# A hybrid decoder layer on eight cores: another order of work on ScalarE and VectorE at the start, and the last output tile handled in quarters

## The chip, the cores and the metric

The kernel runs on the 8 cores of one Trainium2 chip. Each core computes one of the 8 batch elements, with no exchange between cores. The metric is the device time of the slowest core in microseconds. A core has TensorE (PE), VectorE (DVE), ScalarE (ACT), GpSimd (POOL) and SyncE (SP), which run their own instruction streams and wait for each other on semaphores; DMAs are issued here by SyncE, ScalarE and GpSimd.

## The reference

One pre-norm layer and a final norm, for x of 2048 tokens by 2048 channels for each core:

```python
mod = jax.nn.silu(c) @ w_ada[l] + b_ada[l]
shift, scale, gate = jnp.split(mod, 3, axis=-1)
h = _rmsnorm(x, norm_gain[l]) * (1.0 + scale[:, None, :]) + shift[:, None, :]
proj = jnp.einsum('bsd,de->bse', h, w_in[l])          # 9 parts of 2048 columns
a_u, a_v, a_z, b_q, b_k, b_v, b_z, g_a, g_b = jnp.split(proj, SPLIT_POINTS, axis=-1)
y_a = _gmlp_branch(gelu(a_u), gelu(a_v), a_z, ...)     # causal 128x128 mixing
y_b = _diff_attn_branch(b_q, b_k, b_v, b_z, lam, ...)  # 8 heads, two softmax maps each
m = sigmoid(g_a) * (y_a @ w_branch_a[l]) + sigmoid(g_b) * (y_b @ w_branch_b[l])
x = x + gate[:, None, :] * (m @ w_out[l])
return _rmsnorm(x, final_norm_gain)
```

## The kernel before

The tokens are 16 tiles of 128 or 4 blocks of 512, the channels 16 chunks of 128. The normed input is kept transposed in SBUF as `hT` (4 blocks, 16 chunks). The stages follow each other: h and the keys of heads 0 to 3 together, then attention by heads with the projections of the next head between, then the gMLP branch, the remaining merge gates, the merge, and the output projection with the final norm.

**The start.** For each tile of x, SyncE loads it (`load_x`, L449), ScalarE squares it with a row sum (`square`, L1034), VectorE makes the mean (L1252), GpSimd the power -1/2 (L602), VectorE scales the tile to bf16 (`scale_x`, L1255). TensorE transposes four 128x128 parts at a time (`quad(n)`, L755, n = 16 x block + chunk) into one of three PSUM banks in turn, so that quad n waits until piece n-3 is evacuated. Pieces with even n are evacuated by VectorE (`h_even`, L1267), odd ones by ScalarE (`h_odd`, L1046), both with the factor of the adaLN scale. The adaLN shift is added later, into `hT` (`shift_h`, L1281).

The adaLN vectors come from 32 pieces of `w_ada` of 1 MB each, 16 for the scale and then 16 for the shift (P = 16 to 31). SyncE loads a piece (`load_ada`, L456) as soon as its buffer is free: piece P waits for the cast of piece P-4, and pieces 16 to 19, which lie over the tiles of x, for `scale_x` of tiles 12 to 15. VectorE casts even pieces (`cast`, L1262), ScalarE odd ones (`cast`, L1041), each into one of two bf16 buffers, so that cast P waits for the sums of piece P-2. TensorE makes the sums of one piece in 16 matmuls of one column (`ada(P)`, L743). A quarter of the shift is ready after four pieces (`shift_quarter`, L1325, which holds one more cast).

The projections are groups of 16 matmuls of 512 columns (`project(n)`, L794 and L791; the first twelve partly in `k_tile`, L769). Groups 0 to 31 are keys: by four, block 0 of heads 0 and 1, block 0 of heads 2 and 3, blocks 1 of both, blocks 2 and 3 of heads 0 and 1, blocks 2 and 3 of heads 2 and 3. Groups 32 to 47 are Q of head 0 and two gate channels, for each of the four blocks; they read the shifted `hT`. Up to group 47 four PSUM banks are used in turn, so that group n waits for the evacuation of group n-4, which ScalarE does (`evac`, L1106 for heads 0 and 1, L1100 with a store from ScalarE's own queue at L1102 for heads 2 and 3). Within groups 12 to 19 a `quad` stands after every fourth matmul, 32 to 47 in groups 12 to 15 and 48 to 63 in groups 16 to 19. `ADA_AT` (L179) tells after which groups the sums of the next shift piece stand:

```python
ADA_AT = {14: 1, 15: 1, 16: 1, 17: 1, 18: 1, 19: 2, **{n: 1 for n in range(20, 29)}}
```

The weights of the groups lie in two slabs (`ring`). The columns of Q and G of head 0 (QG 0) are loaded by GpSimd in two halves (L404, L405) when group 23, the last reader of that slab, has ended; group 32 waits for both. The next slab, V and Z of head 0, is loaded in the same way after group 31.

**The end.** For the 12 last output tiles TensorE makes four groups of 16 matmuls (L1007), one for each quarter cb of 512 columns. VectorE multiplies by the gate (`gated`, L1486), GpSimd adds the quarter to the tile of x (`residual`, L717), ScalarE squares the whole tile with a row sum (L1244) when its four quarters are added, VectorE makes the mean (L1491), GpSimd the power (L722), VectorE scales and multiplies by the gain (L1494), SyncE stores 1 MB (L576) and at the end waits for all stores.

## Time and profile before

| what | us |
|---|---|
| time, median of 2 runs | 3143.39 (3143.12 to 3143.65) |
| the profiled execution, its own time | 3140.66 |
| its span on the slowest core, first to last instruction | 3139.1 |
| spans of the 8 cores | 3128.4 to 3139.1 |
| TensorE busy | 2970.3 (95%) |
| VectorE, ScalarE, GpSimd busy | 1348.3, 999.1, 925.1 |
| mean granted TensorE clock, slowest core | 0.989 |

All times of the rows below are microseconds from the start of the span of the slowest core (core 0). The duration of matmuls overlaps with the next one, so their starts are what to read; in a row of the timeline the time in brackets is how long the engine stood before, and what is taken to have released it. Where the engine named had long been done, another thing was waited for.

### The profile page before, as it was taken

Reading aid. Unit: us, or ns where it says so; the run is one execution under the profiler, and the core shown is the slowest. Engines: PE = TensorE matmul, PEld = TensorE weight load, DVE = VectorE, ACT = ScalarE, POOL = GpSimd, SP = SyncE. Lnnn points to the kernel's source line nnn. Section 1 sums busy time; section 2 is a strip of 40 time slices with the busy share of each in tenths; the row PEclk is TensorE's granted clock in tenths of the full one; section 3 lists DMA queues with packets and bytes.
Section 4 is the critical chain, followed back from the end, with each engine's and each line's share of the span. In section 5 each row is a group of like instructions: output and inputs, shape, how many; then the busy total and the mean of one; then the engine's idle time right before and its main releaser. Section 6 shows DMA issues by size and latency. Waiting matters only on the chain.

```text
span 3139.1 us, 44057 instructions; the slowest of 8 cores (3128.4 to 3139.1 us)
## 1 busy us (share of the span) xinstructions
PE 2970.3 (95%) x14886; PEld 1428.2 (45%) x15180; DVE 1348.3 (43%) x1801; ACT 999.1 (32%) x1879; POOL 925.1 (29%) x1302
## 2 busy tenths in 40 slices
PE   1789999999999999999999999999999999999998
PEld 1444444444454444444444444444444444444443
DVE  1322788787878787878000323232100122122333
ACT  2631545454544545454222633333211000000111
POOL 0000737474655546373200000000000122222343
PEclk8899999999999999999999999999999999999999
DMA  9875455555444444455512424324688754467862
GB/s 241 279 208 83 60 96 83 96 83 81 75 73 75 71 72 72 77 78 96 114 27 34 48 47 70 52 41 74 122 179 144 186 92 92 82 102 146 201 226 107
DMA packets 458282, 328.57 MB, mean 105 GB/s; under 512 B 191824, under 2 KB 422608, under 8 KB 451536
## 3 DMA queue, kind: packets, MB, share of 16 engines
q0 software_dynamic: 185184, 109.10, 28.6%
q1 hardware_dynamic: 261360, 206.15, 24.3%
q10 hardware_dynamic: 11520, 10.49, 1.1%
q8 instruction: 127, 2.08, 0.3%
q14 instruction: 91, 0.75, 0.1%
HBM read 331.99 MB, written 58.72 MB: 124 GB/s over the span
## 4 chain that ended last, share of the span: by engine, by line
PE 80%; POOL 9%; issue 4%; DVE 3%; DMA 3%; ACT 1%; SPq 1%; POOLq 0%; DVEq 0%; ACTq 0%
PE psall L794 18%; PE psall L994 14%; PE psall L937 14%; PE psall L1007 7%; PE psall L898 7%; PE psall L970 7%; PE psall L791 5%; PE psall L854 3%; PE psall L866 2%; DMA wps<-w_ada 2%; POOL gz L616 2%; POOL tz L610 2%; DVE Sb L1364 2%; POOL tz L612 2%; POOL var L648 1%
## 5 line engine op out<-in xcount | busy, mean ns | idle before, releaser
L794 PE MATMUL psall<-hT,ring 128*128 128x512 bf16 x2872 | 702.3, 382 | 10.9 <-ACT kT L1106 2.6
L791 PE MATMUL psall<-ring,hT 128*128 128x512 bf16 x1994 | 477.0, 379 | 3.7 <-ACT qT L1093 1.3
L937 PE MATMUL psall<-hT,ring 128*128 128x512 bf16 x2002 | 444.0, 379 | 2.4
L794 PEld LDWEIGHTS psall<-hT,ring 128*128 128x128 bf16 x2944 | 283.5, 98 | 334.0 <-issue 19.7
L1364 DVE SCALAR_TENSOR_TENSOR Sb<-dist,psall 128x1024 f32<-128x1024 f32 (+7 forms) x384 | 339.2, 904 | 157.5 <-PE psall L854 153.5
L1157 ACT ACTIVATE Sb<-Sb,nm 128x128 bf16<-128x128 f32 (+15 forms) x256 | 308.3, 1205 | 285.3 <-DVE nm L1368 284.9
L1368 DVE TENSOR_REDUCE nm<-Sb 128x1 f32<-128x128 f32 (+15 forms) x256 | 329.3, 1286 | 26.8 <-DVE Sb L1364 0.5
L937 PEld LDWEIGHTS psall<-hT,ring 128*128 128x128 bf16 x2048 | 199.1, 98 | 234.3
L791 PEld LDWEIGHTS psall<-ring,hT 128*128 128x128 bf16 x2048 | 197.0, 98 | 218.5 <-issue 0.7
L854 PE MATMUL psall<-kT,qT 128*128 128x512 bf16 (+3 forms) x630 | 218.1, 346 | 46.6 <-DVE Sb L1364 42.9
L1244 ACT ACTIVATE junk<-xo 128x2048 bf16<-128x2048 f32 x16 | 30.6, 1910 | 634.8 <-POOL xo L717 634.8
L994 PE MATMUL psall<-yb,ring 128*128 128x512 bf16 x1004 | 230.1, 379 | 1.1
L994 PE MATMUL psall<-ya,ring 128*128 128x512 bf16 x1003 | 229.9, 379 | 1.1
L970 PE MATMUL psall<-hT,ring 128*128 128x512 bf16 x1002 | 220.7, 379 | 1.2
L898 PE MATMUL psall<-ring,hT 128*128 128x512 bf16 x1003 | 220.2, 379 | 1.1
L1381 DVE SCALAR_TENSOR_TENSOR Sb<-Sb,rr,Sb 128x128 bf16<-128x128 bf16 (+15 forms) x128 | 189.4, 1480 | 15.1 <-DVE rr L1378 0.7
L1451 DVE SCALAR_TENSOR_TENSOR svb<-psall,lng_s,C2T 128x512 f32<-128x512 f32 x64 | 47.9, 749 | 313.4 <-PE psall L946 313.4
L898 PEld LDWEIGHTS psall<-ring,hT 128*128 128x128 bf16 x1024 | 100.2, 98 | 120.9 <-issue 0.6
L994 PEld LDWEIGHTS psall<-ya,ring 128*128 128x128 bf16 x1024 | 100.2, 98 | 120.8
L994 PEld LDWEIGHTS psall<-yb,ring 128*128 128x128 bf16 x1024 | 100.2, 98 | 120.8
L970 PEld LDWEIGHTS psall<-hT,ring 128*128 128x128 bf16 x1024 | 100.1, 98 | 118.9
L404 POOL DMA_DIRECT2D ring<-w_in x10 | 11.6, 1157 | 471.2 <-PE psall L946 321.4
(123 smaller groups left out, 3009.2 us busy)
## 6 DMA issues: line engine op xcount, KB each, us to landing
ring<-w_in POOLq DMA_DIRECT2D x224, 128.0 KB, 3.6
ring<-w_in POOLq DMA_DIRECT2D x20, 1024.0 KB, 20.5
ring<-w_in POOLq DMA_DIRECT2D x9, 2048.0 KB, 20.7
xt<-x SPq DMA_DIRECT2D x16, 1024.0 KB, 11.2
wps<-w_ada SPq DMA_DIRECT2D x16, 1024.0 KB, 20.4
wpt<-w_ada SPq DMA_DIRECT2D x16, 1024.0 KB, 8.2
sg<-sgT SPq DMA_DIRECT2D x64, 256.0 KB, 4.7
xo<-x SPq DMA_DIRECT2D x16, 1024.0 KB, 6.4
```

The lines of the kernel that those rows point to most:

```text
L791: ins = pe.matmul(bank(n), lhsT=hT[:, tb, k, r * 128:(r + 1) * 128], rhs=sl[:, k, :], start=(k == 0), stop=(k == DC - 1))
L794: ins = pe.matmul(bank(n), lhsT=sl[:, k, off:off + 128], rhs=hT[:, gr[3], k, :], start=(k == 0), stop=(k == DC - 1))
L854: ins = pe.matmul(ps[2 + 2 * (p % 2) + b % 2][:, 0:n], lhsT=qT[:, c, tt * 128:(tt + 1) * 128], rhs=kT[h % 2][:, c, 512 * b:512 * b + n], s ...
L898: ins = pe.matmul(ps[gq % 6], lhsT=hT[:, tt // 4, k, (tt % 4) * 128:(tt % 4 + 1) * 128], rhs=slab[n % 2][:, k, :], start=(k == 0), stop=(k ...
L937: ins = pe.matmul(p_, lhsT=slab[n % 2][:, k, off:off + 128], rhs=hT[:, 2 * hf + q % 2, k, :], start=(k == 0), stop=(k == DC - 1))
L970: ins = pe.matmul(ps[gq % 7], lhsT=slab[n % 2][:, k, jj * 128:(jj + 1) * 128], rhs=hT[:, tb, k, :], start=(k == 0), stop=(k == DC - 1))
L994: ins = pe.matmul(ps[mbank(u, f_)], lhsT=slab[n % 2][:, k, 256 * f_ + jj * 128:256 * f_ + (jj + 1) * 128], rhs=(yb_s if f_ else ya_s)[tb][ ...
L1007: ins = pe.matmul(ps[(u + 1) % 8], lhsT=m_s[tt // 4][:, k, (tt % 4) * 128:(tt % 4 + 1) * 128], rhs=wo_s[cb][:, k, :], start=(k == 0), stop ...
L1157: act.activation(out=Eb[i][c][:, 0:n], in_=Sb[i][c][:, 0:n], func=AF.Exp, scale=-1.0, bias=nm[:, i, c:c + 1], accum_out=lsum[:, i, c:c + 1 ...
L1364: dve.scalar_tensor_tensor(out=Sb[i][c][:, 1024 * b:1024 * b + n], in0=dist[:, x0:x0 + n], scalar=slopes[h], in1=two[:, 0:n], op0=ALU.mult ...
L1368: dve.tensor_reduce(out=nm[:, i, c:c + 1], in_=Sb[i][c][:, 0:(tt + 1) * 128], axis=AX.X, op=ALU.min).then_inc(s_min, 1)
L1381: dve.scalar_tensor_tensor(out=Eb[i][1][:, S:S + n], in0=Eb[i][1][:, 0:n], scalar=rr[:, i:i + 1], in1=Eb[i][0][:, 0:n], op0=ALU.mult, op1= ...
```

## The change

At the start the order on ScalarE and VectorE and the places of the shift sums on TensorE change; nothing is added or left out there. In the last output tile (tt = 15) the squares, the norm and the store go by quarters: ScalarE squares each quarter when it is added; VectorE multiplies quarters 0 and 1 by the gain ahead of the norm; the sums of the first three quarters are added ahead of the fourth; then ScalarE scales quarters 0 and 1 and stores them from its own queue, while VectorE scales quarters 2 and 3, which SyncE stores.

```diff
-    ADA_AT = {14: 1, 15: 1, 16: 1, 17: 1, 18: 1, 19: 2, **{n: 1 for n in range(20, 29)}}
+    ADA_AT = {n: 1 for n in range(15, 31)}
...
 # ScalarE
-                for q in range(4):
-                    square(12 + q)
-                    evac(8 + q)
-                for n in range(12, 20):
+                evac(8)
+                square(12)
+                h_odd(2 * DC + 1)
...
+                evac(14)
+                evac(15)
+                for n in range(16, 20):
                     h_odd(4 * n - 16 + 1)
+                    if n == 16:
+                        cast(17)
+                    elif n == 17:
+                        cast(19)
+                    elif n == 19:
+                        cast(21)
                     h_odd(4 * n - 16 + 3)
-                    if n in (15, 17, 19):
-                        cast(n + 2)
                     evac(n)
                 for n in range(20, 32):
-                    if n < 29 and n % 2 == 0:
-                        cast(n + 3)
+                    if n % 2 and n < 30:
+                        cast(n + 2)
                     evac(n)
...
 # VectorE: scale_x(12) to scale_x(15) between the pieces, cast(16) after piece 44
-                    if k == 6:
+                    if k == 12:
                         shift_quarter(0)
...
 # ScalarE, the last tile
+                for cb in range(ND):
+                    act.wait_ge(s_res, ND * (NT - 1) + cb + 1)
+                    act.activation(out=junk2[:, cb * 512:(cb + 1) * 512], in_=xo[3][:, cb * 512:(cb + 1) * 512], func=AF.Square,
+                                   accum_out=sp4[:, cb:cb + 1]).then_inc(s_lsq, 1)
+                act.wait_ge(s_ors, NT)
+                act.wait_ge(s_lfn, 2)
+                for cb in range(2):
+                    act.activation(out=xo[3][:, cb * 512:(cb + 1) * 512], in_=xo[3][:, cb * 512:(cb + 1) * 512], func=AF.Copy,
+                                   scale=r2[:, NT - 1:NT]).then_inc(s_lna, 1)
+                    act.wait_ge(s_lna, cb + 1)
+                    act.dma_start(out=y[(NT - 1) * 128:NT * 128, cb * 512:(cb + 1) * 512],
+                                  in_=xo[3][:, cb * 512:(cb + 1) * 512]).then_inc(s_ly[cb], 16)
...
 # VectorE, the last tile
+                    if cb in (1, 2):
+                        dve.wait_ge(s_lsq, cb)
+                        dve.tensor_tensor(out=xo[3][:, (cb - 1) * 512:cb * 512], in0=xo[3][:, (cb - 1) * 512:cb * 512],
+                                          in1=fng_bc[:, (cb - 1) * 512:cb * 512], op=ALU.mult).then_inc(s_lfn, 1)
...
+                dve.tensor_scalar(out=v2[:, NT - 1:NT], in0=sp4[:, 3:4], scalar1=sp4[:, 5:6], scalar2=1.0 / D,
+                                  op0=ALU.add, op1=ALU.mult).then_inc(s_ovar, 1)
+                dve.wait_ge(s_ors, NT)
+                for cb in (2, 3):
+                    dve.scalar_tensor_tensor(out=xo[3][:, cb * 512:(cb + 1) * 512], in0=xo[3][:, cb * 512:(cb + 1) * 512],
+                                             scalar=r2[:, NT - 1:NT], in1=fng_bc[:, cb * 512:(cb + 1) * 512],
+                                             op0=ALU.mult, op1=ALU.mult).then_inc(s_lnd, 1)
```

ScalarE around groups 8 to 12 before, from the exponential of lambda on (`xs` is a square, `kT` and `kst` are evacuations of a group, `hT` an odd piece):

```order
L1135 ACTIVATE ld<-ld 128x2
L1034 ACTIVATE xs_66,ss<-xt_61 128x2048
L1106 ACTIVATE kT_99<-psall 128x512
L1034 ACTIVATE xs_66,ss<-xt_62 128x2048
L1106 ACTIVATE kT_99<-psall 128x512
L1034 ACTIVATE xs_66,ss<-xt_63 128x2048
L1106 ACTIVATE kT_100<-psall 128x512
L1034 ACTIVATE xs_66,ss<-xt_64 128x2048
L1106 ACTIVATE kT_100<-psall 128x512
L1046 ACTIVATE hT<-psall,Acoef 128x512 x2
L1100 ACTIVATE kst_81<-psall 128x512
```
and after the change:

```order
L1148 ACTIVATE ld<-ld 128x2
L1119 ACTIVATE kT_99<-psall 128x512
L1047 ACTIVATE xs_66,ss<-xt_61 128x2048
L1059 ACTIVATE hT<-psall,Acoef 128x512
L1119 ACTIVATE kT_99<-psall 128x512
L1047 ACTIVATE xs_66,ss<-xt_62 128x2048
L1059 ACTIVATE hT<-psall,Acoef 128x512
L1119 ACTIVATE kT_100<-psall 128x512
L1059 ACTIVATE hT<-psall,Acoef 128x512
L1047 ACTIVATE xs_66,ss<-xt_63 128x2048
L1119 ACTIVATE kT_100<-psall 128x512
L1059 ACTIVATE hT<-psall,Acoef 128x512 x2
```
Each evacuation of groups 8 to 11 moved ahead of the square that it stood behind, and the odd pieces of block 2 moved up between the squares.

ScalarE from the evacuation of group 14 to that of group 19 before (`wbf` is a cast of a shift piece):

```order
L1100 ACTIVATE kst_83<-psall 128x512
L1102 DMA kS<-kst_83 128x512
L1046 ACTIVATE hT<-psall,Acoef 128x512 x2
L1041 ACTIVATE wbf_76<-wpt_72 128x2048
L1100 ACTIVATE kst_84<-psall 128x512
L1102 DMA kS<-kst_84 128x512
L1046 ACTIVATE hT<-psall,Acoef 128x512 x2
L1106 ACTIVATE kT_99<-psall 128x512
L1046 ACTIVATE hT<-psall,Acoef 128x512 x2
L1041 ACTIVATE wbf_76<-wpt_74 128x2048
L1106 ACTIVATE kT_99<-psall 128x512
```
and after the change:

```order
L1113 ACTIVATE kst_83<-psall 128x512
L1115 DMA kS<-kst_83 128x512
L1113 ACTIVATE kst_84<-psall 128x512
L1115 DMA kS<-kst_84 128x512
L1059 ACTIVATE hT<-psall,Acoef 128x512
L1054 ACTIVATE wbf_76<-wpt_72 128x2048
L1059 ACTIVATE hT<-psall,Acoef 128x512
L1119 ACTIVATE kT_99<-psall 128x512
L1059 ACTIVATE hT<-psall,Acoef 128x512
L1054 ACTIVATE wbf_76<-wpt_74 128x2048
L1059 ACTIVATE hT<-psall,Acoef 128x512
```
The cast of piece 17 moved from behind both odd pieces of group 15 to a place between the two odd pieces of group 16; the next one moved in the same way.

VectorE around the scaling of tiles 12 to 15 before (`ss` and `xs` are one `scale_x`):

```order
L1309 TENSOR_TENSOR neglam<-ld 128x1
L1311 TENSOR_SCALAR neglam<-neglam 128x1
L1313 TENSOR_SCALAR G2h<-G2h 128x256
L1252 TENSOR_SCALAR ss<-ss 128x1
L1255 TENSOR_SCALAR xs_66<-xt_62,rstd 128x2048
L1252 TENSOR_SCALAR ss<-ss 128x1
L1255 TENSOR_SCALAR xs_66<-xt_63,rstd 128x2048
L1252 TENSOR_SCALAR ss<-ss 128x1
L1255 TENSOR_SCALAR xs_66<-xt_64,rstd 128x2048
L1267 TENSOR_SCALAR hT<-psall,Acoef 128x512 x4
L1262 CAST wbf_75<-wpt_71 128x2048
```
and after the change:

```order
L1355 TENSOR_TENSOR neglam<-ld 128x1
L1357 TENSOR_SCALAR neglam<-neglam 128x1
L1359 TENSOR_SCALAR G2h<-G2h 128x256
L1314 TENSOR_SCALAR hT<-psall,Acoef 128x512 x2
L1299 TENSOR_SCALAR ss<-ss 128x1
L1302 TENSOR_SCALAR xs_66<-xt_61,rstd 128x2048
L1314 TENSOR_SCALAR hT<-psall,Acoef 128x512
L1299 TENSOR_SCALAR ss<-ss 128x1
L1302 TENSOR_SCALAR xs_66<-xt_62,rstd 128x2048
L1314 TENSOR_SCALAR hT<-psall,Acoef 128x512
L1299 TENSOR_SCALAR ss<-ss 128x1
L1302 TENSOR_SCALAR xs_66<-xt_63,rstd 128x2048
```
The first two even pieces of block 2 moved ahead of the four scalings, which now stand between the later pieces.

## Rows read from the trace of the kernel before

**Rows 1.** Who waited for whom, 100 to 330 us: total, times, longest
```profile
PE psall L743 <- ACT wbf L1041: 10.3, 4, 3.0
...
PE psall L755 <- DVE hT L1267: 6.3, 2, 5.0
```

**Rows 2.** Timeline of TensorE, 140 to 260: start us, us, line, operands, idle before
```profile
145.88 1.02 PE L794 MATMUL psall<-hT,ring 128*128 128x512 bf16 x4 [2.33 <-ACT kT L1106]
...
160.10 1.03 PE L794 MATMUL psall<-hT,ring 128*128 128x512 bf16 x4
...
161.19 1.03 PE L794 MATMUL psall<-hT,ring 128*128 128x512 bf16 x4
...
173.45 0.54 PE L743 MATMUL psall<-scb,wbf 128*128 128x1 bf16 x16 [3.00 <-ACT wbf L1041]
...
210.21 3.61 PE L794 MATMUL psall<-hT,ring 128*128 128x512 bf16 x16
...
217.92 3.61 PE L794 MATMUL psall<-hT,ring 128*128 128x512 bf16 x16
...
253.86 57.03 PE L794 MATMUL psall<-hT,ring 128*128 128x512 bf16 x251 [2.30 <-DVE hT L1281]
```

**Rows 3.** Timeline of ScalarE, 140 to 175
```profile
143.16 1.89 ACT L1034 ACTIVATE xs<-xt 128x2048 bf16<-128x2048 f32 x1
...
145.06 0.58 ACT L1106 ACTIVATE kT<-psall 128x512 bf16<-128x512 f32 x1
...
171.40 1.90 ACT L1041 ACTIVATE wbf<-wpt 128x2048 bf16<-128x2048 f32 x1
```

**Rows 4.** Timeline of VectorE, 154 to 162 us
```profile
154.54 0.87 DVE L1267 TENSOR_SCALAR hT<-psall,Acoef 128x512 bf16<-128x512 bf16 x2
...
160.77 1.22 DVE L1262 CAST wbf<-wpt 128x2048 bf16<-128x2048 f32 x1
```

**Rows 5.** Windows: PE, PEld, DVE, ACT, POOL busy, PEclk, DMA share, GB/s
```profile
205.00:210.00 5.00, 5.00 (x21) 1.87 (x20) 0.00 (x0) 0.13 (x1) 0.00 (x0) 0.56 0.94 256
210.00:220.00 10.00, 9.92 (x87) 5.11 (x86) 3.67 (x7) 3.59 (x4) 0.00 (x0) 1.00 0.94 308
260.00:270.00 10.00, 9.99 (x47) 4.57 (x47) 0.00 (x0) 1.65 (x3) 0.62 (x1) 1.00 1.25 135
```

**Rows 6.** Timeline of GpSimd, issues of QG 0
```profile
222.08 1.18 POOL L404 DMA_DIRECT2D ring<-w_in  x1 [68.85 <-PE psall L794]
223.25 1.16 POOL L405 DMA_DIRECT2D ring<-w_in  x1
```

**Rows 7.** Timeline of SyncE's queue, 215 to 222 and 223 to 226 us
```profile
216.39 0.92 SPq L456 DMA_DIRECT2D wpt<-w_ada  x2
...
224.09 0.37 SPq L456 DMA_DIRECT2D wpt<-w_ada  x1
```

**Rows 8.** Tile ring, 180 to 330 us: issue to landing
```profile
DMA to landing us min/median/max: 3.3/15.3/30.4
```

**Rows 9.** DMA issues, median us to landing: 220 to 226, then 250 to 262 us
```profile
ring<-w_in POOLq DMA_DIRECT2D x2, 1024.0 KB, 26.4
...
ring<-w_in POOLq DMA_DIRECT2D x2, 1024.0 KB, 19.8
```

**Rows 10.** Timeline of all engines, the last 20 us
```profile
3123.28 3.62 PE L1007 MATMUL psall<-ring,m 128*128 128x512 bf16 x16
...
3127.84 1.26 POOL L717 TENSOR_TENSOR xo<-xo,tm 128x512 f32<-128x512 f32 x1 [2.19 <-DVE tm L1486]
...
3129.25 1.91 ACT L1244 ACTIVATE junk<-xo 128x2048 bf16<-128x2048 f32 x1 [11.81 <-POOL xo L717]
...
3132.30 2.35 DVE L1494 SCALAR_TENSOR_TENSOR xo<-xo,r,fng_bc 128x2048 f32<-128x2048 f32 x1 [0.80 <-POOL r L722]
3134.72 0.33 SPq L576 DMA_DIRECT2D y<-xo  x1
```

**Rows 11.** DMA issues of the whole span, median us to landing
```profile
ybT<-ybst SPq DMA_DIRECT2D x32, 256.0 KB, 2.7
```

More of the change, by code:

```diff
@@ L170, in build_program @@
     r2 = at("r2", [128, NT], F32, X + 90240)
+    sp4 = at("sp4", [128, 8], F32, X + 90304)
     NXO = len(xo)
@@ L368, in build_program @@
         s_on = sem("out_normed")
+        s_lsq = sem("last_squares")
+        s_lpre = sem("last_partial_sums")
+        s_lfn = sem("last_gained")
+        s_lna = sem("last_normed_act")
+        s_lnd = sem("last_normed_dve")
+        s_ly = [sem("last_y%d_stored" % i) for i in range(4)]
         spent = [None] * (2 * H + 4)
@@ L583, in _ @@
                     sp.dma_start(out=m_s[tb][:], in_=mTv[:, :, tb * 512:(tb + 1) * 512]).then_inc(s_m[tb - 1], 16)
-                for tt in range(NT):
+                for tt in range(NT - 1):
                     store_y(tt)
@@ L588, in _ @@
                         load_xo(tt + NXO)
+                for cb in (2, 3):
+                    sp.wait_ge(s_lnd, cb - 1)
+                    sp.dma_start(out=y[(NT - 1) * 128:NT * 128, cb * 512:(cb + 1) * 512],
+                                 in_=xo[3][:, cb * 512:(cb + 1) * 512]).then_inc(s_ly[cb], 16)
                 for i in range(NXO):
-                    sp.wait_ge(s_yo[i], 16 * (NT // NXO))
+                    sp.wait_ge(s_yo[i], 16 * (NT // NXO - (i == 3)))
+                for cb in range(4):
+                    sp.wait_ge(s_ly[cb], 16)
             @block.gpsimd
@@ L1237, in _ @@
                     act.activation(out=dst, in_=ps[gq % 7], func=AF.Sigmoid).then_inc(s_gev, 1)
-                for tt in range(NT):
+                for tt in range(NT - 1):
                     act.wait_ge(s_res, ND * (tt + 1) if tt >= 4 else 13 + tt)
@@ L1314, in _ @@
                                   op0=ALU.mult).then_inc(s_lam, 1)
-                for tt in range(13, 16):
-                    scale_x(tt)
-                for k in range(0, DC, 2):
-                    h_even(2 * DC + k)
-                    if k == 6:
-                        cast(16)
+                h_even(2 * DC)
+                h_even(2 * DC + 2)
+                scale_x(12)
+                h_even(2 * DC + 4)
+                scale_x(13)
+                h_even(2 * DC + 6)
+                scale_x(14)
+                h_even(2 * DC + 8)
+                h_even(2 * DC + 10)
+                scale_x(15)
+                h_even(2 * DC + 12)
+                cast(16)
+                h_even(2 * DC + 14)
                 def shift_quarter(j):
@@ L1337, in _ @@
                         cast(18)
-                    if k == 6:
+                    if k == 12:
                         shift_quarter(0)
@@ L1502, in _ @@
                     out_norm(tt)
-                for tt in range(4, NT):
+                for tt in range(4, NT - 1):
                     for cb in range(ND):
@@ L1506, in _ @@
                     out_norm(tt)
+                for cb in range(ND):
+                    gated(ND * (NT - 1) + cb, cb)
+                    if cb in (1, 2):
+                        dve.wait_ge(s_lsq, cb)
+                        dve.tensor_tensor(out=xo[3][:, (cb - 1) * 512:cb * 512], in0=xo[3][:, (cb - 1) * 512:cb * 512],
+                                          in1=fng_bc[:, (cb - 1) * 512:cb * 512], op=ALU.mult).then_inc(s_lfn, 1)
+                dve.wait_ge(s_lsq, 2)
+                dve.tensor_scalar(out=sp4[:, 4:5], in0=sp4[:, 0:1], scalar1=sp4[:, 1:2], scalar2=D * EPS,
+                                  op0=ALU.add, op1=ALU.add).then_inc(s_lpre, 1)
+                dve.wait_ge(s_lsq, 3)
+                dve.wait_ge(s_lpre, 1)
+                dve.tensor_scalar(out=sp4[:, 5:6], in0=sp4[:, 4:5], scalar1=sp4[:, 2:3], scalar2=1.0,
+                                  op0=ALU.add, op1=ALU.mult).then_inc(s_lpre, 1)
+                dve.wait_ge(s_lpre, 2)
+                dve.wait_ge(s_lsq, 4)
+                dve.tensor_scalar(out=v2[:, NT - 1:NT], in0=sp4[:, 3:4], scalar1=sp4[:, 5:6], scalar2=1.0 / D,
+                                  op0=ALU.add, op1=ALU.mult).then_inc(s_ovar, 1)
+                dve.wait_ge(s_ors, NT)
+                for cb in (2, 3):
+                    dve.scalar_tensor_tensor(out=xo[3][:, cb * 512:(cb + 1) * 512], in0=xo[3][:, cb * 512:(cb + 1) * 512],
+                                             scalar=r2[:, NT - 1:NT], in1=fng_bc[:, cb * 512:(cb + 1) * 512],
+                                             op0=ALU.mult, op1=ALU.mult).then_inc(s_lnd, 1)
     return nc
```

18 lines of the change are left out of this document (17 added, 1 removed).

## The prediction

> **What bounds the kernel now.** I read the list of waits over 100 to 330 us first, since TensorE is busy for 95% of the span and only the time in which it stands can be won. In that stretch it stands 10.3 us ahead of adaLN sums for ScalarE's casts and 6.3 us ahead of transposes for VectorE [rows 1]; the timeline of TensorE shows another 2.33 us ahead of group 12 and 2.30 ahead of group 32, 21.2 us in all, a few of them before 110 us, where the change does nothing. The same timeline gives the pace where nothing stands in its way: four matmuls and one set of four transposes take 161.19 - 160.10 = 1.09 us, so a group with four such sets 4.36 us; a group and one set of adaLN sums behind it (217.92 - 210.21) / 2 = 3.855 us [rows 2], of which 3.45 are the sixteen matmuls and 0.40 the sums. Group 23 starts at 217.92, group 24 so at 221.78, and group 32, the first that reads the columns of Q and G of head 0, at 253.86 [rows 2].
>
> The waits have owners in the code. ScalarE squares tile 12 for 1.9 us and only then evacuates group 8 [rows 3]. VectorE scales tiles 13 to 15 and only then takes the first transposed piece of block 2, at 154.54 [rows 4]; TensorE's third set after it waits 5.0 us for that. ScalarE casts the piece that the next sum needs only after it has turned both odd pieces, at 171.40, and TensorE waits 3.0 us, to 173.45 [rows 2, 3]. Each such stop is followed by some microseconds at the lower level of TensorE's clock (1.2 instead of 2.4 GHz): in 205 to 210 us the granted clock is 0.56 with TensorE busy all the time, which loses 2.2 us in that stretch alone, while in 260 to 270 us, dense, it is 1.00 [rows 5].
>
> The last wait is another matter. It is put down to VectorE's shift, but that engine had long shifted block 0. What ends it is a transfer: GpSimd issues the two halves of QG 0 at 222.08 and 223.25 [rows 6], and the longest landing of this tile in the stretch is 30.4 us [rows 8], so the second half lands at 253.65 and TensorE starts 0.2 us later. With a median of 26.4 us for the pair [rows 9] the first half took 22.4 and landed at 244.5, so the second needed 9.2 us more.
>
> **The change, head of the kernel.** I follow TensorE forward with the durations above.
> Group 12 waits for the evacuation of group 8. Without tile 12's square ahead of it that comes 145.06 - 143.16 = 1.90 us earlier [rows 3]; with the 0.82 us from the start of the evacuation to the first matmul (145.88) [rows 2], group 12 starts at 143.98.
> Groups 12 to 15 take 4 x 4.36 = 17.4 us, to 161.4. Nothing stands in their way: VectorE now takes pieces 32 and 34 as they come, ahead of tile 12: at about 145.3 (144.0, four matmuls, a transpose and its way) and 147.5. On ScalarE the four squares (7.6 us), eight odd pieces (0.6 each), and the evacuations fill about 20 us of work without a gap of note, and each piece comes 0.5 to 3 us before TensorE needs it. The scaling of tile 15 ends at 160.0, before group 16 turns it. At the end of group 15 come the sums of piece 16 (0.4) and a wait of about 0.6 us, since piece 47 is turned only after the end of the group: group 16 starts at 162.4. GpSimd has nothing in its queue here but the powers of the tiles. SyncE is moved too: it may issue piece 16 only when tile 12 is scaled, at 150.2 instead of 147.5, but the cast is due at 160.4, ten microseconds later.
> Groups 16 to 19 take 4 x (4.36 + 0.40) = 19.0 us. The cast of piece 17 now starts after one odd piece at 165.4 and takes 1.90 us; TensorE is there at 166.7 and waits 0.75 us. In group 19 the cast of piece 21 stands ahead of the last odd piece, which group 20 wants: 0.9 us. Group 20 starts at 183.1.
> Groups 20 to 23 take 4 x 3.855 = 15.4 us: group 24 starts at 198.5, 23.3 us earlier than before. That is nearly all of the first three waits and of the slow clock behind them.
>
> Then the transfer decides. GpSimd issues the half slabs 0.30 us after group 24 starts, at 198.8, and nothing makes the transfer itself faster; 31.57 us from issue to landing, as before, would end at 230.4, and TensorE reaches group 32 at 198.5 + 7 x 3.855 + 3.45 = 228.9. But the shift pieces now come one for each group to the 31st, so that more of them go beside this transfer. Before, SyncE issued two pieces 5.7 us ahead of it (216.39), one behind it (224.09), and the distances at once after that [rows 7]. Now each waits for the cast that frees its buffer: the sums of group 22 end at 194.6, and the two casts behind them (VectorE 0.4 for the bias and 1.2 [rows 4], ScalarE 0.2 + 1.9) let two pieces go at 196.2 and 196.8, only 2.2 us ahead of the transfer; the cast behind the sums of group 23 lets one go at 199.9, and that in group 25 (202.4, an evacuation whose store goes from the same engine, some 0.7, and the cast) the last at 205.0, with the distances behind it. That is 3.5 us less of transfer done before, 1.08 MB at the 308 GB/s of 210 to 220 us [rows 5], and one piece of 1.05 MB more. In that stretch the engines are full (share 0.94), so 2.13 MB / 0.308 = 6.9 us are added. QG 0 lands at 198.8 + 31.6 + 6.9 = 237.3, and group 32 starts at 237.5. The gain at this point is 253.86 - 237.5 = 16.4 us, and TensorE stands 8.6 us, where it stood 2.3. The bounds of this term are no delay (0) and, if a piece took as long as the second half alone (9.2 us for 1.05 MB), 2.03 x 9.2 = 18.7 us; I take 6.9, since the row of the rate is of such pieces in the same queue.
> The Trainium skill (DMA: Bandwidth & Descriptors, Issuing engines are not separate DMA queues) says that transfers started by any engine end up on the same 16 DMA engines and interleave. The trace agrees: this pair has a median landing of 26.4 us beside the pieces, the next pair, alone, 19.8 [rows 9]. By that rule the delay of 6.9 us stands; if the queues were independent the sum would be 6.9 us less.
> A stop of 8.6 us instead of 2.3 also leaves a longer stretch at the half clock: I take 1.0 us more than now, bounds 0 and 2.2, the loss in 205 to 210 us [rows 5]. The shift of block 0 ends some 1.5 us after the sums of group 30, under group 31; the other blocks are shifted under groups 32 to 47. They cost nothing, and without that cover block 0 would cost those 1.5 us. Head: 16.4 - 1.0 = 15.4 us. From group 32 on every wait hangs on the engines or on slabs asked for by TensorE's progress, so I let the attention stages shift as they are.
>
> **The change, last tile.** The last matmul ends at 3126.90; gate, then GpSimd's addition to 3129.10, stay [rows 10]. The square of the whole tile (1.91) becomes one of a quarter. No row has a square of 512 columns; it lies between 0 and 1.91, and I take the 0.58 of a 128x512 evacuation [rows 3]: -1.33. Three quarters are squared under the last matmul groups and the two sums of one column under the last addition. The scaling of 2.35 us and its issue, 3132.30 to 3134.72, become two quarters on each engine: VectorE about 2 x 0.6; ScalarE 0.58, 0.1 to its own semaphore, 0.33 and 0.1 for the issue, and 0.58 again, so the last store goes out 1.75 us after the power instead of 2.42: -0.65. The store: 3134.72 to the end of the span at 3139.1 is 4.4 us for 1 MB; a 256 KB store takes 2.7 [rows 11], and with the rest of the wait at the end about 3.1: -1.3. Sum 3.3, bounds 1.5 (the four quarters land no sooner than one) and 4.5. The added waits on VectorE (for the squares of quarters 0 and 1) hold the gate of quarter 2 for 0.9 us, which the next matmul group of 3.45 us covers.
>
> **Sum.** 15.4 + 3.3 = 18.7 us. The profiled execution took 3140.66 us (span 3139.1), so it would take 3122.0; the median of the runs is 2.7 us above it, and 3143.39 - 18.7 = 3124.7 us.
>
> **Rivals.**
> A. The transfer is not slowed by the pieces. For it: they go by different queues, and no row shows what share of the engines each is given. Against it: the 26.4 us beside 19.8 [rows 9]. Group 32 starts at 230.5, a gain of 23.3, and no longer a slow clock: 3143.39 - 23.3 - 3.3 = 3116.8.
> B. The head gains less, because the new order stops TensorE twice for 2.7 to 3.0 us ahead of a sum, as it now does [rows 1], with some 1.7 us of slow clock behind each. For it: pieces 17 and 21 are cast with less than 1 us to spare. Against it: their transfers have 10 us and more. 9.4 us less: 3134.1.
> C. The wait for QG 0 grows past the old one. For it: GpSimd's queue is the one that loses when pieces come more densely. If the halves came one after the other, each in the 30.4 us of the slowest row [rows 8], the second would land at 198.8 + 60.8 = 259.6 and group 32 start at 259.8, 5.9 us later than now; with 1.0 of clock and less 3.3 at the end 3147.0, slower. It decides from 57.2 us on, where 31.6 are taken now. Against it: 31.6 is with some three megabytes beside it, and only 2.13 come to that.
> D. The gain of the last tile does not come (stores of quarters as slow as one): 1.8 us less, within the range of each.
>
> **How the numbers follow.** My case 0.56, A 0.17, B 0.22, C 0.05 (D lies in all). The range takes in A and B, each with a few microseconds: 3113 to 3135. All cases lie within 1% of before; 2%, 63 us here, is about what a measurement of this kernel can tell from no change. Faster by over 2%: 0.01, within: 0.97, slower: 0.02.
>
> **What would show it.** In the profile after: group 12 at about 144.0, no stop of over 1 us up to group 23 and the clock 1.00 from 145 to 228; group 24 at 198.5; the second half slab lands 37 us after its issue and TensorE stands 8 to 9 us ahead of group 32; first scores 15 to 16 us earlier; 8.9 us from the last matmul to the end of the span in place of 12.2. Wrong, if group 24 starts after 203, if the transfer lands in under 33 or over 42 us, or if the attention stages change their length by over 3 us.

## The result, and the profile after

The changed kernel takes 3127.61 us in the median of its runs, against 3142.62 us for the kernel before. The ratio is 0.9958 with a 95% interval from 0.9949 to 0.9967: 13.2 us less (10.4 to 16.0). The ratio leaves out executions in which the cores of one half of the chip, or of both, ran some per cent longer at a lower granted clock, so it differs a little from the ratio of the medians. The forecast was 3124.7 us, 18.7 us less: the time lies in the range, the way was right, and the gain is some 5 us smaller than forecast. The profiled execution has a span of 3125.4 us on its slowest core, 6 (the kernel before: 3139.1 on core 0), 13.7 us less.

The list of waits over 100 to 330 us, core 6 (who waited for whom, total, times, longest):

```profile
PE psall L807 <- DMA ring<-w_in: 11.1, 1, 11.1
...
PE psall L756 <- ACT wbf L1054: 3.4, 2, 2.8
...
PE psall L768 <- DVE hT L1314: 1.3, 1, 1.3
```

Against [rows 1], ScalarE's casts cost 3.4 us where they cost 10.3, VectorE's pieces 1.3 where they cost 6.3. In their place stands one wait of 11.1 us for the weights of QG 0. The timeline of TensorE shows where (lines are shifted: L807 are the groups, L756 the adaLN sums, L867 the scores):

```profile
142.79 1.02 PE L807 MATMUL psall<-hT,ring 128*128 128x512 bf16 x4 [0.45 <-ACT kT L1119]
...
166.44 0.54 PE L756 MATMUL psall<-scb,wbf 128*128 128x1 bf16 x16 [0.56 <-ACT wbf L1054]
...
182.08 3.61 PE L807 MATMUL psall<-hT,ring 128*128 128x512 bf16 x16 [0.86 <-ACT hT L1059]
...
197.49 3.61 PE L807 MATMUL psall<-hT,ring 128*128 128x512 bf16 x16
...
239.21 57.86 PE L807 MATMUL psall<-hT,ring 128*128 128x512 bf16 x251 [11.13 <-DMA ring<-w_in]
298.01 0.22 PE L867 MATMUL psall<-kT,qT 128*128 128x128 bf16 x1 [0.95 <-ACT gft L1101]
```

The reader is to compare with [rows 2]. Group 12 starts at 142.79 instead of 145.88 (forecast 144.0), with 0.45 us of waiting instead of 2.33. The sums of piece 17 wait 0.56 us where they waited 3.00. Group 20 (182.08) waits 0.86 us for the last odd piece, as the forecast had it (0.9). Group 24 starts at 197.49; before it was 221.78. But group 32 starts only at 239.21, after 11.13 us, and the first scores at 298.01 (311.84 before). The windows show that the slow clock has gone from the stretch of the stops (columns as in [rows 5]): first the kernel before, then the changed one, whose third row begins with group 32.

```profile
145.00:165.00 20.00, 14.07 (x90) 7.65 (x92) 9.65 (x18) 12.06 (x19) 2.19 (x4) 0.91 0.75 205
165.00:185.00 20.00, 16.03 (x143) 9.17 (x144) 3.94 (x8) 7.38 (x10) 0.00 (x0) 0.91 0.51 174
```

```profile
145.00:165.00 20.00, 19.34 (x154) 11.09 (x155) 10.22 (x18) 15.56 (x23) 2.19 (x4) 1.00 0.71 204
165.00:185.00 20.00, 18.42 (x179) 10.85 (x180) 7.91 (x15) 11.32 (x14) 0.00 (x0) 1.00 0.97 278
...
239.00:249.00 10.00, 9.79 (x34) 3.92 (x36) 0.00 (x0) 0.73 (x2) 1.61 (x2) 0.74 0.95 84
```

Mean busy time of TensorE rises from 14.07 and 16.03 to 19.34 and 18.42 us of 20, and the granted clock from 0.91 to 1.00. Behind the stop of 11 us it is 0.74 over ten microseconds.

The transfer, against [rows 6] to [rows 8]: GpSimd's issues, SyncE's issues of the shift pieces and of the distances (L479), and the landing of the two half slabs.

```profile
197.80 1.93 POOL L411 DMA_DIRECT2D ring<-w_in  x1 [40.35 <-PE psall L807]
199.72 1.15 POOL L412 DMA_DIRECT2D ring<-w_in  x1
228.62 10.86 POOL L411 DMA_DIRECT2D ring<-w_in  x1 [27.75 <-PE psall L807]
```

```profile
195.59 0.92 SPq L463 DMA_DIRECT2D wpt<-w_ada  x2
...
199.03 0.37 SPq L463 DMA_DIRECT2D wpt<-w_ada  x1
...
204.34 0.37 SPq L463 DMA_DIRECT2D wpt<-w_ada  x1
204.76 1.04 SPq L479 DMA_DIRECT2D dist<-c_dist  x1
```

```profile
DMA to landing us min/median/max: 30.8/35.0/39.2
```

Two pieces are issued 2.2 us ahead of the transfer, one 1.2 us and one 6.5 us behind its first issue, as the forecast had it. The second half lands at 199.72 + 39.2 = 238.92, 41.1 us after the first issue, where it took 31.57.

The last tile, core 6, against [rows 10]: the last matmul group, GpSimd's last addition, the square of the last quarter, the sum of the squares, the two scalings on each engine, and ScalarE's last store.

```profile
3111.26 3.62 PE L1020 MATMUL psall<-ring,m 128*128 128x512 bf16 x16
...
3115.82 1.26 POOL L730 TENSOR_TENSOR xo<-xo,tm 128x512 f32<-128x512 f32 x1 [0.88 <-DVE tm L1539]
...
3117.18 0.63 ACT L1282 ACTIVATE junk<-xo 128x512 bf16<-128x512 f32 x1 [1.42 <-POOL xo L730]
...
3118.01 0.21 DVE L1575 TENSOR_SCALAR v<-sp 128x1 f32<-128x1 f32 x1 [1.86 <-ACT junk L1282]
...
3119.01 1.41 DVE L1579 SCALAR_TENSOR_TENSOR xo<-xo,r,fng_bc 128x512 f32<-128x512 f32 x2 [0.80 <-POOL r L735]
3119.06 0.72 ACT L1287 ACTIVATE xo<-xo,r 128x512 f32<-128x512 f32 x1 [1.16 <-POOL r L735]
...
3120.29 0.72 ACT L1287 ACTIVATE xo<-xo,r 128x512 f32<-128x512 f32 x1 [0.51 <-ACT xo L1287]
3121.08 0.34 ACTq L1290 DMA_DIRECT2D y<-xo  x1
```

```profile
y<-xo SPq DMA_DIRECT2D x2, 256.0 KB, 3.5
y<-xo ACTq DMA_DIRECT2D x2, 256.0 KB, 3.8
```

From the end of the last matmul (3111.26 + 3.62 = 3114.88) to the end of the span are 10.5 us, on the other cores 9.9 to 10.0; before it was 12.2 on core 0 and 12.0 on the others. Core 6 is thus the exception at the end. Core 0 is like the others: here are its last store in the kernel before, 1 MB, then its four quarters in the changed one, with the fastest, the median and the slowest time from issue to landing. The quarter that leaves first lands after 2.7 us, the one that leaves last after 3.4.

```profile
y<-xo SPq DMA_DIRECT2D x1, 1024.0 KB, 4.1
```

```profile
DMA to landing us min/median/max: 2.7/3.2/3.4
```

The 8 cores of one execution do not agree at the start, so a single core is a poor witness of a few microseconds. For each kernel I therefore read five things on all eight cores: GpSimd's first issue of QG 0, the time from it to the landing of the second half, the start of the first scores, the time from there to the first matmul of the output projection, and the time from the last matmul to the end of the span. The table has their means over the cores, and the measured ratio to the kernel before.

| kernel | issue | issue to landing | first scores | scores to output | end | ratio (95% interval) |
|---|---|---|---|---|---|---|
| before | 219.7 | 29.8 | 307.8 | 2593.6 | 12.0 | 1 |
| changed | 198.3 | 39.2 | 295.9 | 2594.3 | 10.0 | 0.9958 (0.9949 to 0.9967) |
| e_old_tail | 199.3 | 38.3 | 296.7 | 2595.3 | 12.1 | 0.9960 (0.9948 to 0.9973) |
| e_old_head | 219.6 | 30.4 | 308.6 | 2594.5 | 10.1 | 1.0001 (0.9991 to 1.0010) |
| e_dist_late | 199.4 | 36.5 | 295.4 | 2594.5 | 10.0 | 0.9950 (0.9936 to 0.9963) |
| e_halves | 200.4 | 37.8 | 288.1 | 2593.8 | 10.0 | 0.9939 (0.9925 to 0.9952) |
| e_earlier | 198.2 | 36.7 | 293.4 | 2593.6 | 10.0 | 0.9937 (0.9921 to 0.9952) |
| e_all3 | 198.6 | 33.8 | 285.2 | 2594.3 | 10.1 | 0.9908 (0.9894 to 0.9923) |
| e_one_store | 198.6 | 39.3 | 296.7 | 2593.8 | 9.8 | 0.9945 (0.9928 to 0.9963) |
| e_sq_first | 206.2 | 38.5 | 303.4 | 2593.8 | 10.2 | 0.9965 (0.9949 to 0.9982) |
| e_cast_behind | 201.4 | 37.9 | 298.0 | 2593.6 | 9.9 | 0.9960 (0.9945 to 0.9975) |
| e_best | 198.1 | 33.8 | 284.3 | 2594.0 | 9.8 | 0.9907 (0.9875 to 0.9939) |

Within one kernel the first scores of the cores lie 3 to 12 us apart (before: 301.5 to 311.8, changed: 290.0 to 298.0), so differences of the means under a microsecond say little. The same holds for the landing: the four kernels whose loads at the start are the same (changed, e_old_tail, e_one_store, e_halves) have 37.8 to 39.3 us.

### The profile page after: what moved, and what is told of

Its sections match the earlier page's. It is cut to its first block, busy times and chain, and to the rows that moved or that the text cites. A ratio compares the mean times of both kernels' runs of the same rounds, so it can differ in the third digit from the quotient of the medians.

```text
span 3125.4 us, 44092 instructions; the slowest of 8 cores (3114.7 to 3125.4 us)
## 1 busy us (share of the span) xinstructions
PE 2957.8 (95%) x14887; PEld 1423.8 (46%) x15180; DVE 1347.5 (43%) x1806; ACT 1001.2 (32%) x1887; POOL 935.7 (30%) x1302
## 4 chain that ended last, share of the span: by engine, by line
PE 77%; POOL 9%; issue 5%; DMA 4%; DVE 2%; SPq 1%; ACT 1%; POOLq 0%; ACTq 0%; DVEq 0%
PE psall L807 17%; PE psall L950 14%; PE psall L1007 13%; PE psall L1020 7%; PE psall L911 7%; PE psall L983 7%; PE psall L804 4%; PE psall L867 3%; PE psall L879 2%; DMA wps<-w_ada 2%; POOL gz L629 2%; POOL tz L623 2%; DVE Sb L1417 2%; POOL tz L625 2%; POOL var L661 1%
## 5 line engine op out<-in xcount | busy, mean ns | idle before, releaser
L807 PE MATMUL psall<-hT,ring 128*128 128x512 bf16 x2872 | 696.2, 380 | 18.6 <-DMA ring<-w_in 11.1
L807 PEld LDWEIGHTS psall<-hT,ring 128*128 128x128 bf16 x2944 | 281.8, 98 | 338.8 <-issue 22.8
L867 PE MATMUL psall<-kT,qT 128*128 128x512 bf16 (+3 forms) x632 | 218.9, 346 | 46.3 <-DVE Sb L1417 42.5
L411 POOL DMA_DIRECT2D ring<-w_in x10 | 22.0, 2196 | 442.8 <-PE psall L959 321.4
## 6 DMA issues: line engine op xcount, KB each, us to landing
wpt<-w_ada SPq DMA_DIRECT2D x16, 1024.0 KB, 10.2
```

The costliest lines, as they stand in the source:

```text
L807: ins = pe.matmul(bank(n), lhsT=sl[:, k, off:off + 128], rhs=hT[:, gr[3], k, :], start=(k == 0), stop=(k == DC - 1))
L867: ins = pe.matmul(ps[2 + 2 * (p % 2) + b % 2][:, 0:n], lhsT=qT[:, c, tt * 128:(tt + 1) * 128], rhs=kT[h % 2][:, c, 512 * b:512 * b + n], s ...
```

## The experiments

All are edits of the changed kernel; of a diff that repeats itself the first lines stand. My account at this point: the changed order takes away the stops, the transfer of QG 0, slowed by the pieces beside it, gives a part back, and the last tile gives 2 us or less.

**The start alone** (e_old_tail).

```diff
-                for tt in range(NT - 1):
+                for tt in range(NT):
...
-                act.wait_ge(s_osq, NT - 1)
-                for cb in range(ND):
-                    act.wait_ge(s_res, ND * (NT - 1) + cb + 1)
-                    act.activation(out=junk2[:, cb * 512:(cb + 1) * 512], in_=xo[3][:, cb * 512:(cb + 1) * 512], func=AF.Square,
-                                   accum_out=sp4[:, cb:cb + 1]).then_inc(s_lsq, 1)
...
```

> The changed start with the old last tile (one square, one norm, one store of 1 MB). My account: the start gives 13 to 15 us and the last tile 1.7 (read from its two profiles: 12.2 against 10.5 us from the last matmul to the end of the span), so the time is 3142.6 - 12 = about 3130, ratio 0.9960 to 0.9968, and the end after the last matmul is 12.2 us again. Rival (the end gives the 3.3 us forecast): 3 us or more slower than the changed kernel, ratio above 0.9968.

12.1 us after the last matmul, and a ratio of 0.9960, as expected; the other kernel's 0.9958 is no different by the intervals. The account holds: nearly all of the gain is the start's. The time alone would not have told the rival apart, the mean of 12.1 against 10.0 does: 2.1 us.

**The last tile alone** (e_old_head): `ADA_AT`, ScalarE's and VectorE's order from the kernel before.

> The old start with the changed last tile. My account: 1.7 us gained at the end alone, ratio about 0.9995, with 10.5 us after the last matmul; group 32 starts at about 254 as in the kernel before, with a stop of about 2 us. Rival (the forecast of the last tile): 3.3 us, ratio 0.9990.

The end takes 10.1 us, but the ratio is 1.0001, and 0.9990 lies just outside its interval (0.9991 to 1.0010). Two microseconds at the end are seen in every profile and are too small for the time of the slowest of eight cores. On core 0 TensorE waits 3.28 us for the cast of the last shift piece here, ahead of sums at 245.34, and runs from there without a stop, past the landing at 250.7. So the stop of about 2 us ahead of group 32 did not come on this core, and its first scores come at 315.35, 3.5 us later than in the kernel before: the core's own spread.

**The distances behind the transfer** (e_dist_late).

```diff
+                sp.wait_ge(s_ring[0], landed[2])
                 sp.dma_start(out=dist[:], in_=c_dist).then_inc(s_dist, 16)
```

> The changed kernel, but SyncE loads the distances (1 MB) only when both halves of QG 0 have landed; nothing needs them before the first scores some 60 us later. My account (the transfers share saturated DMA engines): the second half lands 3.4 us or a little more earlier after its issue (39.2 us becomes 34 to 36), group 32 starts 3 to 5 us earlier and the time falls by as much, ratio about 0.9945. Rival A (the queues do not slow each other, the wait is the transfer's own length or the waiting of GpSimd's issue): the landing stays at 38 to 39 us and the time at that of the changed kernel.

The landing fell from 39.2 to 36.5 us, 2.6 us for 1 MB taken out of the way, where 3.4 were expected; against the 37.8 to 39.3 of the kernels with the same loads it is 1.2 to 2.7 us. The first scores moved by 0.6 us only, not by 3 to 5; a part of that is the transfer's later issue in this execution, 1.1 us. The time (0.9950) cannot be told from 0.9958. This speaks against rival A, but neither the landing of one execution nor the time decides it; the two edits together do (e_all3, below).

**The shift pieces one group earlier** (e_earlier).

```diff
-    ADA_AT = {n: 1 for n in range(15, 31)}
+    ADA_AT = {15: 1, 16: 1, 17: 1, 18: 1, 19: 2, **{n: 1 for n in range(20, 30)}}
...
-                    if n % 2 and n < 30:
-                        cast(n + 2)
+                    if n < 29 and n % 2 == 0:
+                        cast(n + 3)
```

> The changed kernel with the shift pieces 21 to 31 one group earlier (two sums behind group 19, the last behind group 29). My account (shared, saturated DMA engines): about 1.2 MB less goes beside the transfer of QG 0, its landing after the first issue falls from 39.2 us (mean of the cores) to 35 to 36, and the first scores come 2.5 to 4 us earlier, mean over the cores. Rival A (the transfer is not slowed by the pieces, the longer landing has another cause): landing within 1 us of 39.2 and first scores within 1 us.

The landing takes 36.7 us, not the 35 to 36 expected, and the first scores come 2.5 us earlier at the same issue time (198.2 against 198.3): at the lower edge of my account, and against rival A. Ratio 0.9937. The packets of SyncE's queue between issue and landing are 4.5 MB on the mean of the cores, against 5.1 in the changed kernel, so only 0.65 MB went out of the way and not 1.2. GpSimd's first issue also became shorter, 1.18 us on core 0 in place of 1.93, so that 0.7 of the 2.5 us come from the second half being asked for sooner:

```profile
198.61 1.18 POOL L411 DMA_DIRECT2D ring<-w_in  x1 [40.35 <-PE psall L807]
199.78 1.16 POOL L412 DMA_DIRECT2D ring<-w_in  x1
```

**Each half awaited by itself** (e_halves).

```diff
-                pool.dma_start(out=slab[s][:, :, 0:256], in_=lo).then_inc(s_ring[s], 16)
+                pool.dma_start(out=slab[s][:, :, 0:256], in_=lo).then_inc(s_q0 if n == 2 else s_ring[s], 16)
...
-                    if j:
+                    if j == 2 and kind == "Q":
+                        pe.wait_ge(s_q0, 16)
+                    elif j:
                         pe.wait_ge(s_ring[j % 2], landed[j])
```

> The changed kernel, but groups of Q of head 0 wait only for the first half slab (a semaphore of its own) and the gate groups for both. My account: the first half lands some 9 us ahead of the second, so group 32 starts at 229 to 231 instead of 239, and group 34, 6.9 us later, waits 2 to 4 us for the second half; together 6 to 8 us less, ratio about 0.9935. Rival: both halves land together (their packets are interleaved), group 32 gains under 2 us and the time stays within 2 us of the changed kernel.

TensorE's timeline of core 1, groups 32 and 34:

```profile
231.16 7.07 PE L810 MATMUL psall<-hT,ring 128*128 128x512 bf16 x32 [1.08 <-DVE hT L1331]
239.73 48.51 PE L810 MATMUL psall<-hT,ring 128*128 128x512 bf16 x224 [1.51 <-DMA ring<-w_in]
```

Stops of 1.08 and 1.51 us are left of one of 10, and the first scores come 7.8 us earlier (288.1). So what TensorE stood for was the second half, which no Q group reads; the gate groups do, 6.9 us later. Ratio 0.9939, 6 us below the changed kernel, though the two intervals still touch. Expected 6 to 8: held.

**All three** (e_all3).

> Three edits together on the changed kernel: Q of head 0 waits for its own half only, shift pieces one group earlier, distances loaded behind the transfer. My account: with the halves alone the stop ahead of group 32 is nearly gone, so the other two add only the 1 to 2 us that are left at groups 32 and 34: first scores at 285 to 287 us (288.1 with the halves alone), ratio 0.9925 to 0.9940. Rival (each edit gains on its own): another 5 us, first scores at 283 or less.

First scores at 285.2, within the 285 to 287 expected and not at the rival's 283; no stop of a microsecond between groups 24 and 48 on seven of the eight cores. The other two edits add 2.9 us to the halves, of which 1.8 are an earlier issue of the transfer in this execution (198.6 against 200.4). The landing comes 33.8 us after the issue, 5.3 us less than in the changed kernel and 4.0 less than the lowest of the four with the same loads: this decides against rival A. The ratio, 0.9908, is better than I gave it (0.9925 to 0.9940). Most of that lies in the reference: e_one_store, which has the changed kernel's start and was measured against the same runs of the kernel before, has 0.9945 where the changed kernel has 0.9958. From 0.9945 to 0.9908 are 12 us, and the first scores come 11.5 us earlier.

**The old order of squares and scalings** (e_sq_first): squares 12 to 15 ahead of evacuations 8 to 11, the four scalings ahead of piece 32.

```diff
-                evac(8)
-                square(12)
-                h_odd(2 * DC + 1)
...
+                for q in range(4):
+                    square(12 + q)
+                    evac(8 + q)
+                for k in range(1, 13, 2):
+                    h_odd(2 * DC + k)
```

> The changed kernel with the squares of tiles 12 to 15 ahead of the evacuations of groups 8 to 11 again, and VectorE's four scalings ahead of the first pieces of block 2; places of casts and sums as changed. My account: the stops of 2.3 and 5.0 us and 1.5 us of half clock behind them come back, the transfer of QG 0 is issued 8 to 9 us later (mean 206 to 207 us against 198.3) and the first scores come 8 to 9 us later, ratio about 0.9985. Rival (the 10 us that TensorE stands ahead of group 32 anyway take it up): first scores less than 3 us later.

TensorE's timeline, core 5:

```profile
144.40 1.02 PE L807 MATMUL psall<-hT,ring 128*128 128x512 bf16 x4 [2.34 <-ACT kT L1119]
...
153.68 0.38 PE L768 MATMUL psall<-ident_b,xs 128*128 128x128 bf16 x4 [3.31 <-DVE hT L1305]
...
244.33 55.88 PE L807 MATMUL psall<-hT,ring 128*128 128x512 bf16 x250 [9.48 <-DVE hT L1319]
```

The two stops are back (2.34 us and 3.31 us, the second shorter than the 5.0 expected), the transfer is issued 8.0 us later and the first scores come 7.4 us later, a little less than the 8 to 9 expected. The rival falls: the stop ahead of group 32 takes nothing up, because the transfer that ends it is asked for by TensorE's own progress and moves with it. The ratio I had given, 0.9985, lies outside the interval of the measured 0.9965 (0.9949 to 0.9982). Against 0.9958 that is 2 us only; against the 0.9945 of e_one_store, measured with the same runs of the kernel before, it is 6 us, which fits the first scores.

**The casts behind both odd pieces** (e_cast_behind).

```diff
                     h_odd(4 * n - 16 + 1)
+                    h_odd(4 * n - 16 + 3)
                     if n == 16:
                         cast(17)
...
-                    h_odd(4 * n - 16 + 3)
                     evac(n)
```

> The changed kernel with ScalarE's casts of pieces 17, 19 and 21 behind both odd pieces of their group again, sums where the change has them. My account: TensorE waits about 3 us for piece 17 where it waited 0.6, with some 1.5 us of half clock behind it, and the transfer of QG 0 is issued 3 to 5 us later (mean 201.5 to 203 us against 198.3); the first scores come 3 to 5 us later, ratio 0.9968 to 0.9975. Rival (the stop ahead of group 32 takes it up, or the 3 us stop costs no clock): first scores less than 2.5 us later.

Core 6, the sums of piece 17, and the windows behind them (columns as above):

```profile
169.91 0.54 PE L756 MATMUL psall<-scb,wbf 128*128 128x1 bf16 x16 [2.73 <-ACT wbf L1054]
```

```profile
170.00:175.00 5.00, 4.78 (x35) 2.54 (x36) 0.48 (x1) 0.94 (x2) 0.00 (x0) 0.66 0.81 241
175.00:180.00 5.00, 4.95 (x53) 3.08 (x53) 0.97 (x2) 3.40 (x4) 0.00 (x0) 1.00 0.86 287
```

The stop is 2.73 us and the clock 0.66 in the five microseconds behind it. The transfer is issued 3.2 us later, at my lower edge, but the first scores only 2.0 us: the rival's "less than 2.5" came true. The landing took 1.3 us less (37.9), within the spread of the same loads, and the stop ahead of group 20 is 0.66 us in place of 0.86. So this part of the change is worth 2 to 3 us at the first scores, less than the 3 to 5 I gave it; the ratio (0.9960) does not resolve it.

**One store** (e_one_store).

```diff
-                for cb in (2, 3):
-                    sp.wait_ge(s_lnd, cb - 1)
-                    sp.dma_start(out=y[(NT - 1) * 128:NT * 128, cb * 512:(cb + 1) * 512],
-                                 in_=xo[3][:, cb * 512:(cb + 1) * 512]).then_inc(s_ly[cb], 16)
+                sp.wait_ge(s_lna, 2)
+                sp.wait_ge(s_lnd, 2)
+                sp.dma_start(out=y[(NT - 1) * 128:NT * 128, :], in_=xo[3][:]).then_inc(s_ly[0], 16)
...
-                    act.wait_ge(s_lna, cb + 1)
-                    act.dma_start(out=y[(NT - 1) * 128:NT * 128, cb * 512:(cb + 1) * 512],
-                                  in_=xo[3][:, cb * 512:(cb + 1) * 512]).then_inc(s_ly[cb], 16)
```

> The changed kernel, but the last tile is stored by SyncE in one DMA of 1 MB when all four quarters are scaled. My account (at the end a store of 256 KB takes as long as the rest of 1 MB, so quartering the store gains nothing and only the smaller square counts): 10.0 us from the last matmul to the end of the span, within 0.4 us of the changed kernel's 9.97 (median of the cores). Rival (the forecast: a quarter lands 1.3 us sooner than the whole): 11.2 us or more.

The end of core 0, VectorE's and ScalarE's two scalings and SyncE's one store:

```profile
3115.52 1.41 DVE L1574 SCALAR_TENSOR_TENSOR xo<-xo,r,fng_bc 128x512 f32<-128x512 f32 x2 [0.80 <-POOL r L733]
3115.56 1.33 ACT L1285 ACTIVATE xo<-xo,r 128x512 f32<-128x512 f32 x2 [1.16 <-POOL r L733]
3117.03 0.33 SPq L598 DMA_DIRECT2D y<-xo  x1
```

9.8 us on the mean, no longer than with four stores (10.0). ScalarE has both scalings done 1.33 us after it starts, where the issue between them made it 1.95 (3119.06 to 3121.01 above). On the mean of the cores the one store goes out 1.6 us after the power instead of 2.2, and takes 4.2 us to the end of the span where the last quarter takes 3.8. The rival falls: what the quarter gains in landing, the issues between the scalings cost again.

**The best of them** (e_best): e_all3 with the one store.

> The three edits of the last run together (Q waits for its own half, pieces one group earlier, distances behind the transfer) and the last tile stored in one DMA. My account: the end takes 9.8 instead of 10.0 us, all else as with the three edits: ratio 0.9900 to 0.9915, no difference from them that can be measured. Rival (one store costs something beside the other transfers of the end): 0.5 us or more after the last matmul than with four.

0.9907 with a wide interval, the same as e_all3; the end 9.8 us. Both beat both kernels, by some 0.9% and 0.5%: e_all3 29 us against the kernel before (interval 24 to 33). The profiled execution of e_all3 holds 24 of them (span 3114.9 on the slowest core, 3139.1 before).

## Why the forecast was right or wrong, point by point

*The stops at the start.* Right. Group 24 was forecast at 198.5 and came at 197.49 on core 6; on the mean of the cores the transfer is issued 21.4 us earlier than before. The small waits that were to stay (0.6, 0.75 and 0.9 us) came as 0.17 and 0.33, 0.56, and 0.86. That core 6 is 1.0 us ahead of the forecast at group 24 stands already at group 12 (142.79, forecast 144.0). Two parts were shown apart: squares and scalings 8.0 us (e_sq_first), casts 3.2 us (e_cast_behind), 11.2 of the 21.4 us together. In the kernel before two more sums stand late in the same way, for pieces 19 and 21:

```profile
188.53 0.54 PE L743 MATMUL psall<-scb,wbf 128*128 128x1 bf16 x16 [2.73 <-ACT wbf L1041]
...
202.56 0.99 PE L743 MATMUL psall<-scb,wbf 128*128 128x1 bf16 x32 [2.73 <-ACT wbf L1041]
```

Neither run brings these two stops back, since in both the sums stand where the change has them, from group 15 on. So the remaining 10 us are put down to the places of the sums; no run moved these alone, and that part is argued. That the whole start gives the 21 us is shown by e_old_head (issue at 219.6).

*The transfer takes a part back.* Right in its mechanism, the size too small. What went through SyncE's queue (q1) between the first issue and the landing of the second half, in packets, MB and share of the 16 DMA engines' time, core 0 of the kernel before and core 6 of the changed one:

```profile
q1 hardware_dynamic: 1343, 3.41, 33.4%
```

```profile
q1 hardware_dynamic: 2216, 5.16, 43.2%
```

On the mean of the cores it is 3.1 MB before and 5.1 MB now: 2.0 MB more, where the forecast had 2.13. The landing follows them: 29.8 us with 3.1 MB (before), 33.8 with 3.4 (e_all3), 36.5 with 4.1 (e_dist_late), 36.7 with 4.5 (e_earlier), 39.2 with 5.1 (changed). The forecast took 6.9 us; the delay was 9.4 us on the mean (29.8 to 39.2) and 9.5 from core 0 to core 6. At the 2.6 us a megabyte of e_dist_late 2.0 MB are 5.2 us, and the longer issue adds 0.75 (1.93 instead of 1.18). Some 3 us of the delay stay open, and e_all3 shows them by themselves: with 0.3 MB more than before and the short issue its landing takes 4.0 us more. A part of them may lie at the head of the transfer: on the mean of the cores the first packet of GpSimd's queue starts 2.6 us after the issue in the kernel before, 4.8 in e_all3 and 6.2 in the changed one. That the pieces issued just ahead hold the engines there would fit, and was not tried.

*Rival A* (no delay) fell with the same runs. *Rival B* (two stops of 3 us left) did not come. *Rival C* (slower) would have needed 57 us. *D*, the stores, came true in the main: below.

*The clock behind the longer stop.* 1.0 us more was taken; from group 32 to the first scores core 6 takes 58.80 us, core 0 took 57.98: 0.8.

*The last tile.* The term was mis-sized: 3.3 us forecast, 2.0 measured (12.0 to 10.0 on the mean; 1.7 from core 0 to core 6). Its three parts, by the means of the cores: the square of a quarter saved 1.3 us, as forecast (on core 6 the last addition starts at 3115.82 and VectorE can take the sum at 3118.01, 2.2 us, against 3.5 before). From the power to the issue of the last store it became 2.5 to 2.2 us, 0.35 saved and not 0.65. From that issue to the end of the span it became 4.2 to 3.8 us, 0.4 saved and not 1.3; this is most of the miss. The 2.7 us that I used holds for the quarter that leaves first; of four that leave from two queues within 1.3 us the last lands after 3.4 us on core 0, where 1 MB took 4.1. Core 6 has 3.8 for the median of its two slower stores, and an end of 10.5. e_one_store shows that nothing is left of the gain of the quartered store. The Trainium skill (DMA: Bandwidth & Descriptors, Rules for kernel authors) says that spreading DMAs over several issuing engines adds no bandwidth and saves only their issue time; the trace agrees, and here the issue on ScalarE cost 0.6 us besides.

*The stages between.* Taken as unmoved: 2593.6 us before and 2594.3 after on the mean, and 2593.6 to 2595.3 over all kernels. Up to the last matmul the output stage takes 221.2 us in the kernel before, 222.3 in the changed one, 222.1 with the old start and 222.6 with the old last tile. So the run-to-run spread is as large as the difference, and neither part of the change can be made out in it.

*The reference for the sum.* The forecast subtracted from core 0 of the kernel before, whose first scores (311.84) are the latest of its eight by 1.3 us and 4 us behind their mean. By the means, first scores come 11.9 us earlier, not 15.4. With the slowest cores it is 13.8, less 0.8 and 1.0 us in the stages between, and 1.7 at the end: 13.7, the difference of the two spans. Terms: transfer 2.6 us, last tile 1.6, stages 1.8, gained back 1.0 at group 24: 5.0 of the 18.7.

## What to carry to other kernels

When stops are taken out ahead of a transfer that the engine's own progress asks for, what moves together keeps its distance, and the transfer becomes the next stop if more goes beside it: count the bytes that other queues issue between its request and its use. Look then which part of the transfer the first reader needs; a semaphore for each half was worth 7.8 us where moving the other transfers was worth 0.6 and 2.5. And do not price the end of a kernel by small stores that stood alone elsewhere: cut in four that leave together, the last store landed only some 0.5 us sooner than the whole, and the issues between took that back.
